# An accumulating scatter of weighted expert rows, 8 KB runs for the gate and up weights, and a gather that leaves out padding rows

## The diff under test

`y_d` is gone. ScalarE multiplies each block's output by its slots' weights while it copies it out of PSUM, and GpSimd adds the 128 rows to the tokens' rows in `acc_d`, in DRAM, by an indirect DMA with an add. Each such scatter waits until the one before it has landed; the gather of a pair is issued two pairs ahead, before the scatters. `acc_d` starts as the shared expert's output; the residual has a DRAM tensor of its own, `x1_d`. The slot list carries token and weight, so the weights are picked out per choice before the ranks are waited for. Padding slots point at rows from T on, of which the gather leaves out those above T; the gather's buffers are cleared once. A partition's part of a gate or up matrix is 8 consecutive rows (8 KB) where it was 8 rows 128 apart (1 KB each), and the columns of h2 are stored in the matching order. Stage 6 loads `acc_d` and `x1_d` by tile, multiplies by the gate, adds, and norms.

```diff
-MINSLOT = -(-T * TOPK // (2 * B_)) * 2 * B_
+TPAD = T + P
+NACC = 1
...
-        h2_d = nc.dram_tensor("h2_d", [T, D], F32, kind="Internal").ap()
-        base_d = nc.dram_tensor("base_d", [T, D], F32, kind="Internal").ap()
-        tok_d = nc.dram_tensor("tok_d", [NSLOT, 1], F32, kind="Internal").ap()
+        h2_d = nc.dram_tensor("h2_d", [TPAD, D], F32, kind="Internal").ap()
+        x1_d = nc.dram_tensor("x1_d", [T, D], F32, kind="Internal").ap()
+        tok_d = nc.dram_tensor("tok_d", [NSLOT, 2], F32, kind="Internal").ap()
         g2_d = nc.dram_tensor("g2_d", [2, P, D], F32, kind="Internal").ap()
-        y_d = nc.dram_tensor("y_d", [NSLOT, D], F32, kind="Internal").ap()
+        acc_d = [nc.dram_tensor(f"acc_d{i}", [TPAD, D], F32, kind="Internal").ap() for i in range(NACC)]
 
...
+            for rows in blank:
+                halves = rows.rearrange("b (c d) -> (b c) d", c=2)
+                src = zero[:].unsqueeze(1).to_broadcast([P, halves.shape[0] // P, D // 2])
+                pool.dma_start(halves.rearrange("(p r) d -> p r d", p=P), src).then_inc(pad_zero, 16)
             with pool.Fori(0, HEADS) as h:
-                share = (NSLOT - MINSLOT) // HEADS
-                src = zero[:].unsqueeze(1).to_broadcast([P, share * 2 // P, D // 2])
-                pool.dma_start(g.y_d[bass.ds(h * share + MINSLOT, share), :].rearrange("(p b) (c d) -> p (b c) d", p=P, c=2), src).then_inc(y_zero, 16)
...
                 s, n = tok(t)
-                sp.wait_ge(bt_add, t + 1)
-                sp.dma_start(g.base_d[s:s + n, :], bt[t % 2][0:n, :]).then_inc(bt_out[t % 2], 16)
+                sp.wait_ge(bt_ready, t + 1)
+                sp.dma_start(g.acc_d[0][s:s + n, :], bt[t % 2][0:n, :]).then_inc(bt_out[t % 2], 16)
+                sp.wait_ge(xt_ready, t + 1)
+                sp.dma_start(g.x1_d[s:s + n, :], xt[t % 2][0:n, :]).then_inc(xt_out[t % 2], 16)
...
-            pool.dma_start(g.tok_d.rearrange("(p b) o -> p (b o)", p=P), zeros[:]).then_inc(tok_zero, 16)
-            pool.wait_ge(tok_zero, 16)
+            slots = g.tok_d.rearrange("(b s) o -> b (s o)", s=B_)
+            for lo, hi in ((0, P), (P, NBLK)):
+                pool.dma_start(slots[lo:hi, :], fill[0:hi - lo].rearrange("b s o -> b (s o)")).then_inc(tok_zero, 16)
+            pool.wait_ge(tok_zero, 32)
             pool.wait_ge(c1, 4)
             pool.wait_ge(dest_done, 2)
+            pool.wait_ge(w_done, TOPK + 1)
             for t in range(NTT):
                 n = tok(t)[1]
                 for k in range(TOPK):
-                    pool.indirect_dma_start(out=g.tok_d, out_offset=bass.IndirectOffsetOnAxis(ap=g.dest8[0:n, t, k:k + 1], axis=0),
-                                            in_=tokid[0:n, t:t + 1], in_offset=None).then_inc(tok_out, 16)
+                    pool.indirect_dma_start(out=g.tok_d, out_offset=bass.IndirectOffsetOnAxis(ap=dest8[0:n, t, k:k + 1], axis=0),
+                                            in_=pair[0:n, t, k, :], in_offset=None).then_inc(tok_out, 16)
             pool.wait_ge(tok_out, 16 * NTT * TOPK)
 
...
-                    nc.scalar.activation(ht[t % 2][0:n, i * 512:(i + 1) * 512], g.side[i][0:n, :], ACT.Copy).then_inc(ht_done, 1)
+                    nc.scalar.activation(ht[t % 2][0:n].rearrange("n (b m) -> n b m", b=KD)[:, :, i * 64:(i + 1) * 64],
+                                         g.side[i][0:n, :].rearrange("n (m b) -> n b m", b=KD), ACT.Copy).then_inc(ht_done, 1)
...
+            dve.wait_ge(sel_done, NTT)
+            V.tensor_copy(pair[:, :, :, 0], tokid[:].unsqueeze(2).to_broadcast([P, NTT, TOPK])).then_inc(w_done, 1)
+            for k in range(TOPK):
+                ch.step(V.scalar_tensor_tensor(out=pick[:], in0=od[:], scalar=float(k + 1), in1=wn[:],
+                                               op0=ALU.is_equal, op1=ALU.mult))
+                V.tensor_reduce(pair[:, :, k, 1], pick[:], AX, ALU.add).then_inc(w_done, 1)
+                dve.wait_ge(w_done, k + 2)
             dve.wait_ge(rank_mm, 1)
...
-        raw = [sb(f"raw{i}", [P, KD, 2 * FE]) for i in range(2)]
+        raw = [sb(f"raw{i}", [P, 2, KD, FE]) for i in range(2)]
         rawd = [sb(f"rawd{i}", [P, 2, D]) for i in range(2)]
-        wgu = [sb(f"wgu{x}", [P, 2, KD, 2 * FE], F32R) for x in "hl"]
+        wgu = [sb(f"wgu{x}", [P, 2, 2, KD, FE], F32R) for x in "hl"]
...
                     for w, name in enumerate(("we_gate", "we_up")):
-                        sp.dma_start(raw[p][:, :, w * FE:(w + 1) * FE],
-                                     a[name][0][bass.ds(e, 1)].rearrange("e (k p) f -> p (e k) f", p=P)).then_inc(raw_in[p], 16)
+                        sp.dma_start(raw[p][:, w].rearrange("p k f -> p (k f)"),
+                                     a[name][0][bass.ds(e, 1)].rearrange("e (p k) f -> p (e k f)", p=P)).then_inc(raw_in[p], 16)
...
+            for u in range(2):
+                pool.memset(xg[u][:], 0.0).then_inc(x_blank, 1)
+            pool.wait_ge(x_blank, 2)
 
             def gather(c):
                 for u in range(2):
                     pool.wait_ge(x_mm[u], c + 1)
                     b = 2 * c + u
                     pool.indirect_dma_start(out=xg[u][:], out_offset=None, in_=g.h2_d,
-                                            in_offset=bass.IndirectOffsetOnAxis(ap=g.idx[:, b:b + 1], axis=0)).then_inc(x_in[u], 16)
-
+                                            in_offset=bass.IndirectOffsetOnAxis(ap=g.idx[:, b:b + 1], axis=0),
+                                            bounds_check=T, oob_is_err=False).then_inc(x_in[u], 16)
+
+            def scatter(c):
+                for u in range(2):
+                    pool.wait_ge(ys_ready[u], c + 2)
+                    prev = (y_out[1], c * 16) if u == 0 else (y_out[0], c * 16 + 16)
+                    pool.wait_ge(*prev)
+                    if c + u > 0:
+                        pool.sem_inc(y_free[1 - u], 1)
+                    b = 2 * c + u
+                    pool.indirect_dma_start(out=g.acc_d[u % NACC], out_offset=bass.IndirectOffsetOnAxis(ap=g.idx[:, b:b + 1], axis=0),
+                                            in_=ys[u][:], in_offset=None, compute_op=ALU.add).then_inc(y_out[u], 16)
+
+            for c in range(2):
+                gather(c)
             for c in range(NPAIR):
+                if c + 2 < LEAST:
+                    gather(c + 2)
+                elif c + 2 < NPAIR:
+                    with pool.If(used > c + 2):
+                        gather(c + 2)
                 if c < LEAST:
-                    gather(c)
+                    scatter(c)
                 else:
                     with pool.If(used > c):
-                        gather(c)
+                        scatter(c)
             for u in range(2):
-                pool.wait_ge(y_out[u], used * 16 + 16)
+                pool.wait_ge(y_out[u], used * 16)
 
...
-                    ws = [w[:, bass.ds(parity, 1), k, :].rearrange("p g n -> p (g n)") for w in wgu]
-                    mm = three(gps[u][:], [x[:, k, :] for x in xe[u]], ws, k == 0, k == KD - 1)
+                    ws = [w[:, bass.ds(parity, 1), :, k, :].rearrange("p g w n -> p (g w) n") for w in wgu]
+                    mm = three(gps[u][:].rearrange("p (w n) -> p w n", w=2), [x[:, k, :] for x in xe[u]], ws, k == 0, k == KD - 1)
...
             def store(u, c, b):
                 act.wait_ge(y_mm[u], c + 2)
-                act.wait_ge(y_out[u], c * 16 + 16)
-                A(ys[u][:].rearrange("p (a c) -> p a c", a=2), yps, ACT.Copy).then_inc(ys_ready[u], 1)
-                act.wait_ge(ys_ready[u], c + 2)
-                act.dma_start(g.y_d[bass.ds(b * B_, B_), :], ys[u][:]).then_inc(y_out[u], 16)
+                act.wait_ge(y_free[u], c + 1)
+                A(ys[u][:].rearrange("p (a c) -> p a c", a=2), yps, ACT.Identity,
+                  scale=g.wsl[:, bass.ds(b, 1)]).then_inc(ys_ready[u], 1)
...
-        @blk.gpsimd
-        def _(pool):
-            n_ = 0
-            for t in range(NTT):
-                n = tok(t)[1]
-                for k in range(TOPK):
-                    if n_ >= R:
-                        pool.wait_ge(add, n_ - R + 1)
-                    pool.indirect_dma_start(out=yg[n_ % R][0:n, :], out_offset=None, in_=g.y_d,
-                                            in_offset=bass.IndirectOffsetOnAxis(ap=g.dest8[0:n, t, k:k + 1], axis=0)
-                                            ).then_inc(y_in[n_ % R], 16)
-                    n_ += 1
-
-        def store(sp, t):
-            s, n = tok(t)
-            sp.wait_ge(yo_ready, t + 1)
-            dst = o["y_p"][0, s:s + n, :] if t < NT else o["y_s"].rearrange("b t d -> (b t) d")
-            sp.dma_start(dst, yo[t % 2][0:n, :]).then_inc(out_done[t % 2], 16)
-
         @blk.sync
         def _(sp):
-            sp.dma_start(fw[:], a["final_norm_w"].rearrange("(o d) -> o d", o=1).to_broadcast([P, D])).then_inc(c_in, 16)
-            sp.dma_start(g2[:], g.g2_d.rearrange("w p d -> p w d")).then_inc(c_in, 16)
```

(131 more changed lines are left out.)

## What the kernel has to compute

```python
def _moe(h, router_w, router_bias, we_gate, we_up, we_down, ws_gate, ws_up, ws_down):
    # h: (T, D); 64 experts, 8 per token, D_EXPERT = 256, MOE_BLOCK = 128
...
    tok_buf = jnp.full((P,), T, dtype=jnp.int32).at[dest].set(stok)
    w_buf = jnp.zeros((P,), jnp.float32).at[dest].set(sw)
...
    def run(args):
        tok, e = args
        xb = hpad[tok]
        act = jax.nn.silu(xb @ we_gate[e]) * (xb @ we_up[e])
        return act @ we_down[e]

    out = lax.map(run, (tok_buf.reshape(n_blocks, MOE_BLOCK), blk_e)).reshape(P, D)
    routed = jnp.zeros((T + 1, D), out.dtype).at[tok_buf].add(out * w_buf[:, None].astype(out.dtype))[:T]
    shared = (jax.nn.silu(h @ ws_gate) * (h @ ws_up)) @ ws_down
    return routed + shared
...
        x = x + g2[:, None] * ffn
    return _rmsnorm(x, final_norm_w), jnp.stack(new_convs), jnp.stack(new_glas)
```

## Where the time went without the edit

| | |
|---|---|
| time, median of 3 | 2980.69 us (2978.62 to 2980.76) |
| profiled execution: its time, its span | 2975.5 us, 2973.9 us |
| PE, PEld busy in the span | 2516.7 us (85%), 2146.5 us (72%) |
| DVE, ACT, POOL busy | 1370.1 us (46%), 965.0 us (32%), 320.7 us (11%) |
| granted TensorE clock, mean | 0.92 |
| DMA over the span | 511.26 MB, mean 172 GB/s |

### Its profile

One profiled execution on the slowest core, in us unless ns is written; L12 is line 12 of the kernel. 1 busy time (PEld: TensorE's weight loads), 2 busy tenths in 40 slices (PEclk: granted clock), 3 DMA queues, 4 the chain that ended last, 5 costly groups with the idle time before them and its releaser, 6 DMA issues. The chain is left out here.

```text
span 2973.9 us, 42177 instructions
## 1 busy us (share of the span) xinstructions
PE 2516.7 (85%) x13284; PEld 2146.5 (72%) x13285; DVE 1370.1 (46%) x1708; ACT 965.0 (32%) x1072; POOL 320.7 (11%) x293
## 2 busy tenths in 40 slices
PE   8749999999989959999995974999998999999600
PEld 3239889888878859999994743778777778878500
DVE  1142242242342231132325653765877766556378
ACT  1141121021030122221203103665776656556300
POOL 0000000000000000000000072111111111111065
PEclk9869989999999979999997996999999999999855
DMA  8542033051161131231222016988999998779198
GB/s 276 185 142 57 29 139 99 22 184 54 22 215 26 31 129 44 42 100 45 52 86 90 33 61 211 333 311 281 346 349 370 337 330 305 262 258 324 74 339 282
DMA packets 333603, 511.26 MB, mean 172 GB/s; under 512 B 15356, under 2 KB 261478, under 8 KB 333528
## 3 DMA queue, kind: packets, MB, share of 16 engines
q1 hardware_dynamic: 281336, 324.38, 34.3%
q0 software_dynamic: 38080, 134.41, 12.1%
q10 hardware_dynamic: 14112, 51.39, 4.7%
HBM read 392.52 MB, written 117.62 MB: 172 GB/s over the span
## 5 line engine op out<-in xcount | busy, mean ns | idle before, releaser
L1875 DVE TENSOR_TENSOR wgul<-raw,wguh 128x1536 fp32r<-128x1536 f32 (+1 forms) x192 | 296.7, 1577 | 94.0 <-ACT wguh L1799 91.1
L1799 ACT ACTIVATE wguh<-raw 128x1536 fp32r<-128x1536 f32 (+1 forms) x192 | 244.0, 1335 | 94.8 <-issue 54.6
L1700 POOL DMA_INDIRECT xg<-h_d,idx x98 | 140.1, 1430 | 819.0 <-PE acc L1721 808.3
L646 PE MATMUL acc<-h_hi,wi0hi 128*128 128x384 f32 (+1 forms) x480 | 173.9, 362 | 0.0
L1726 PE MATMUL side<-wguh,xe1l 128*128 x392 | 163.4, 417 | 11.8 <-issue 11.2
L1726 PE MATMUL side<-wguh,xe0l 128*128 x392 | 164.1, 419 | 6.0 <-DVE wgul L1875 6.0
L646 PE MATMUL acc<-h_hi,wi0lo 128*128 128x384 f32 (+1 forms) x480 | 165.3, 344 | 0.0
L646 PE MATMUL acc<-h_lo,wi0hi 128*128 128x384 f32 (+1 forms) x480 | 165.0, 344 | 0.0
L646 PE MATMUL acc<-h_hi,wi1hi 128*128 128x384 f32 (+1 forms) x480 | 161.8, 337 | 0.0
L1882 DVE TENSOR_TENSOR wdl<-rawd,wdh 128x2048 fp32r<-128x2048 f32 x64 | 146.5, 2290 | 28.7 <-ACT wdh L1805 27.4
L646 PE MATMUL acc<-h_hi,wi1lo 128*128 128x384 f32 (+1 forms) x480 | 158.1, 329 | 0.0
(11 more groups left out here) (352 smaller groups left out, 5682.6 us busy)
## 6 DMA issues: line engine op xcount, KB each, us to landing
raw<-we_gate SPq DMA_DIRECT2D x64, 1024.0 KB, 6.9
raw<-we_up SPq DMA_DIRECT2D x64, 1024.0 KB, 10.7
rawd<-we_down SPq DMA_DIRECT2D x64, 1024.0 KB, 6.7
y_d<-ys ACTq DMA_DIRECT2D x98, 512.0 KB, 4.7
y_d<-zero POOLq DMA_DIRECT2D x4, 8192.0 KB, 28.5
win<-w_in SPq DMA_DIRECT2D x50, 512.0 KB, 8.8
slab<-w_ada SPq DMA_DIRECT2D x16, 1536.0 KB, 7.1
wr<-w_in SPq DMA_DIRECT2D x16, 512.0 KB, 7.1
```

The costliest lines, as they stand in the source:

```text
L646: mm = nc.tensor.matmul(g.acc[slot][:, i, 0:w], ws[1 - slot][wi][:, k, :], g.hx[xi][:, k, s:s + w], start=(k == 0 and n == 0), stop=(k == ...
L1700: pool.indirect_dma_start(out=xg[u][:], out_offset=None, in_=g.h2_d, in_offset=bass.IndirectOffsetOnAxis(ap=g.idx[:, b:b + 1], axis=0)).th ...
L1799: A(wgu[0][:, p, lo:hi, :], raw[p][:, lo:hi, :], ACT.Copy).then_inc(gu_hi, 1)
L1875: V.tensor_tensor(wgu[1][:, p, lo:hi, :], raw[p][:, lo:hi, :], wgu[0][:, p, lo:hi, :].bitcast(F32), ALU.subtract).then_inc(gu_lo, 1)
```

## On the chip

Faster: a run takes 2.5% less time than it did.

The changed kernel takes 2905.78 us (median, 2897.55 to 2909.52) against 2979.65 us before (four executions; the 2980.69 us above are the median of the first three): ratio 0.9754, 95% interval 0.9726 to 0.9782, 74 us faster. Predicted were 2888 us, 93 us faster. The profiled executions have spans of 2895.7 and 2973.9 us, 78.2 us apart; the times of single executions lie some 10 us apart, so a few microseconds between two traces mean nothing by themselves.

What follows compares the result with a forecast made beforehand. The prediction took stage 6 as bound by its gathers and VectorE's sums, stage 5 as nearly filled by TensorE; -92 - 12 + 11 = -93 us gave 2888 us, range 2862 to 2990 us.

Steps and rivals of the forecast that it cites:

- the last stage: Stage 6: without multiply-adds, first products and gathers, 34 us of VectorE work and 14.9 MB remain; 68 us, so 92 less.
- the last scatter lands late: End of stage 5: the last scatter lands later than a plain store, adding about 5 us.
- The step that failed: Stage 5: a scatter of about 9 to 10 us with its issue hides in the 10.3 us of a block.
- its danger: Stage 5: the chain of scatters, each waiting for the one before; chance 0.20 for a slower kernel.
- turns of 11.8 us: Stage 5: scatters 11.8 us from issue to issue bind it at 1156 us, 145 more; kernel at about 3045 us.
- The weight runs: Stage 5: larger runs make weight loads faster, winning only TensorE's idle rest; an estimated 12 us less.
- weight picks, cleared buffers and a second transpose: Added work: weights picked before the ranks, 3 us; clearing gather buffers and a second slot transpose, an estimated 3 us.

## Afterwards

### Why the direction was right and the gain smaller than predicted

The main cause: the last stage no longer gathers and sums eight expert rows per token. With that stage alone put into the kernel before, the time fell from 2978.67 to 2886.59 us, 92 us, more than the whole change gives (74 us). The prediction priced it by subtraction: 63 multiply-adds of 80.9 us and all gathers leave, 34 us of VectorE work and 14.9 MB of transfers stay, 92 us less, and 5 us back because the last scatter lands late. Measured from the last block's copy to the end it is 86.2 us less, with 34.3 us of VectorE work. In its size this term was right, in part by luck, for its make-up was different. The prediction had the new stage as 51 us of transfers at 292 GB/s and some 17 us around them. In the trace the DMA engines moved 220 GB/s; VectorE started 24.8 us after the last block's copy, when the first loads had landed, and its work with the gaps between took the other 47.2 us.

The step that failed is the scatter: from first block to last, stage 5 became 19.0 us longer where 12 us less were forecast. The prediction said that an accumulate of 9 to 10 us with its issue hides behind a block of 10.3 us, and put nothing into the sum for it. A scatter landed 9.6 us after its issue (median), as assumed, and it did not hide: 84 of the 97 scatters after the first were issued within 1 us of the landing of the one before, so that the scatters ran back to back, with almost no slack for the rest. The prediction had named this chain as its danger, but had priced only turns of 11.8 us. Three things were missing. First, 10.3 us was the whole window of stage 5, entry and drain included, divided by 98 blocks; from first to last block the kernel before took 966.0 us for 97 steps, 9.96 us each, and with the add left out the changed kernel took 9.84 us (954.1 us in all). The scatters came every 10.18 us (1840.1 to 2827.3 us): 9.1 us to land on the mean, a median of 0.8 us from landing to the next issue, and some longer waits. Secondly, GpSimd issues the gathers too, behind its wait for the scatter before, so a late scatter became a late gather: TensorE waited 25.0 us for gathered rows, a wait that the kernel before does not have in its steady stage. Thirdly, the add takes DMA time: for about as many bytes the queue of GpSimd's DMAs took 39.3% of the engines' time, and 24.0% with the add left out.

With the add left out and the chain of waits kept, the kernel took 2866.27 us, so the add costs 39.5 us in all, 30.9 of them in stage 5 by the traces; only 39 of 97 scatters then followed at once on the landing of the one before. With two sum tensors, one for even blocks and one for odd, and two scatters in flight, stage 5 was 13.0 us shorter, but the second tensor cost 9.4 us in the last stage, and the time stayed at 2907.6 us. By these single traces the chain accounts for about 13 of the 31 us; executions of one kernel lie some 10 us apart, so the split is rough. That the other 18 are the accumulates' DMA time is likely from that share and from weight loads that landed later (up matrices 10.8 us after issue with the add, 9.2 without), but no run held the chain and the traffic apart for that part; it stays open.

That the scatters must wait for each other at all is a rule of the Trainium skill: "DMA: Bandwidth & Descriptors", in its "Rules for kernel authors", says that an accumulate reads its destination and writes it later with nothing holding the bytes in between. No run here shows that; all kernels kept the wait between adds to one tensor.

The weight runs were predicted at 12 us. Alone on the kernel before they gave 10.1 us (2968.53 us), and the DMA share of stage 5 fell from 0.91 to 0.84. In the changed kernel with 1 KB runs put back the time was the same (2906.52 against 2905.78 us), so beside the scatter no gain of theirs shows in the time.

At the start 6 us were added for weight picks, cleared buffers and a second transpose, while the first block came 11.0 us earlier. The prediction passed over the zeroing of unused output rows that the change drops; with that put back the kernel took 2919.15 us, 13.4 us more, and its first block came 4.9 us later than in the kernel before. So the 6 us were about right, as far as single traces tell, and the missing term was the zeroing.

Roughly, then, in place of -92, -12 and +11 (5 of them for the late scatter, 6 at the start): the tail is -86 (the late scatter's +5 in it), stage 5 is +19 with the runs in it, and the start is -11, together -78 between the two traces and -74 between the medians. Stage 5 missed its term by 31 us and the start by 17 us in the other direction, so the total came closer to the forecast than its parts, which is luck.

### What to carry to other kernels

A chain in which each transfer waits for the one before hides only if its whole turn (wait, issue, landing under the real load) is shorter than the pace between steady steps; take that pace from the first and last start of a repeated instruction, not from a window with entry and drain. When an engine issues both an early load and a late, waiting store, look for the load's lateness at its consumer. An accumulating DMA can replace a gather and sum at the end, but it is paid in the stage that issues it: here 31 us there for some 86 us at the end.

### What the runs showed of the hardware

The same indirect scatter of 128 rows of 4 KB took GpSimd a median of 1612 ns to issue with the add and 1003 ns without, and GpSimd's DMA queue 15 points more of the 16 engines' time in a 900 us window (39.3% less 24.0%): 138 us for 89 scatters, an estimated 1.5 us of all 16 engines for each. The issues with the add (duration min/median/max in ns, first and last start in us):

```profile
L1741 POOL DMA_INDIRECT acc_d<-ys,idx x98: 1541/1612/3415, 1840.1 to 2827.3; - x98
```

The issues without the add:

```profile
L1741 POOL DMA_INDIRECT acc_d<-ys,idx x98: 950/1003/2636, 1837.2 to 2791.4; - x98
```

Rows that the gather leaves out remain as small packets: between 1840 and 2800 us there are 9535 packets under 512 bytes after the change and 6000 before, 3535 more, where the 98 blocks hold 12544 - 8704 = 3840 padding slots. The packet counts of GpSimd's queue say the same: 13536 before and 27072 after are 94 and 188 times 144 (96 scatters and 92 gathers were issued after the change), so no packet is missing, while the 83.79 MB after fall some 3600 rows of 4 KB short of 188 times 128 rows.
